# Layer norm of a convolution mixer with shifted moments: five channel groups centred and squared ahead of the sixth

### What does this kernel compute?

```python
def layernorm(x, g, b):
    mu = jnp.mean(xf, axis=-1, keepdims=True)
    xc = xf - mu
    y = xc * lax.rsqrt(jnp.mean(xc * xc, axis=-1, keepdims=True) + EPS)
    return y * g + b

def conv_module(z, buf, dw, dw_b, ln_g, ln_b):
    u = z[..., :CONV_CH] * jax.nn.sigmoid(z[..., CONV_CH:])
    y = lax.conv_general_dilated(u_full, dw, (1,), 'VALID', ...) + dw_b
    y = jax.nn.silu(layernorm(y, ln_g, ln_b))

x = x + jnp.concatenate([mix, mo], axis=-1) @ w_o      # mo: cross-attention into 256 memory tokens
```

### What does the change do?

The six groups are no longer centred on the mean of all 768 channels before they are squared. GpSimd now sums groups 0 to 4. TensorE sums that over the partitions ahead of `taps(5)` into a PSUM pair that is free by then (step `first`), and VectorE makes the mean m0 of those 640 channels in `r0` and subtracts it from groups 0 to 4 and, once it is there, from group 5. The squares of these shifted groups are summed as before, in PSUM banks 0 and 1. Since the shifted groups 0 to 4 sum to zero, the sum of shifted group 5 alone over 768 gives the rest d of the mean (in `rb`), and the variance is the mean of the squares less d squared (`tmp` holds d squared, from ScalarE). Then d is subtracted from all groups: 0, 1, 2 and 5 on VectorE, 3 and 4 on GpSimd. `memory_chunk(1, 2)` moves from before the sums to behind the squares. ScalarE's attention `mixH` and the high part of `C_WO0 + 1` move from before the squares to behind the root.

```diff
--- before.py
+++ after.py
@@ -195,7 +195,7 @@
         STEPS_OF = {"memory_norm": ("squares", "added4", "added2", "added", "sums", "root", "done"),
-                    "layer_norm": ("sums", "mean", "squares", "root"),
+                    "layer_norm": ("first", "sums", "mean", "mean2", "variance", "root"),
                     "queries": ("sums", "root", "normed", "turned", "gained", "spread"),
                     "sample": ("s", "max", "exp", "pv", "o", "oT", "hi", "lo"),
                     "memory": ("s", "max", "exp", "prob", "tr", "pT", "pv", "o", "oT", "hi", "lo")}
@@ -625,26 +625,45 @@
                         dve.wait_ge(ev("consts0_in"), 16)
                         taps(c, SHIFTS * STEPS_P[c], 2)
             taps(KC - 1, SHIFTS * STEPS_P[KC - 1] + 2, W)
+
+
+            def center(c, shift):
+                return nc.vector.tensor_tensor(yc[:, c], yc[:, c], shift[:], ALU.subtract)
+            dve.wait_ge(*step("layer_norm", "first"))
+            link(nc.vector.tensor_scalar(halves(r0[:]), acc(1), 1.0 / (CH - P), None, ALU.mult))
+            for c in range(KC - 1):
+                center(c, r0).then_inc(lny_done, 1)
             lo_to(C_MEM[1] + 2)
             join_taps(KC - 1)
+            dve.wait_ge(y_done, KC)
+            dve.wait_ge(ov_free, len(OV))
+            center(KC - 1, r0).then_inc(lny_done, 1)
             lo_to(C_WO0)
-
-
             dve.wait_ge(*step("layer_norm", "sums"))
             nc.vector.tensor_scalar(halves(rb[:]), acc(2), 1.0 / CH, None, ALU.mult).then_inc(step("layer_norm", "mean")[0], 1)
             dve.wait_ge(*step("layer_norm", "mean"))
-            for c in range(KC):
-                nc.vector.tensor_tensor(yc[:, c], yc[:, c], rb[:], ALU.subtract).then_inc(lny_done, 1)
+            dve.wait_ge(ysq_done, KC)
+            center(0, rb)
+            center(1, rb)
+            dve.wait_ge(ysq_used, KC)
+            dve.wait_ge(*step("layer_norm", "mean2"))
+            nc.vector.scalar_tensor_tensor(out=halves(r0[:]), in0=acc(0), scalar=1.0 / CH, in1=halves(tmp[:, 0]),
+                                           op0=ALU.mult, op1=ALU.subtract).then_inc(step("layer_norm", "variance")[0], 1)
+            center(2, rb)
             lo_to(C_WO0 + 1)
             for hp in range(MP):
                 dve.wait_ge(mo_hi, hp + 1)
                 nc.vector.tensor_tensor(mixL[:, hp], qm[:, hp], mixH[:, hp].bitcast(F32), ALU.subtract).then_inc(mo_lo, 1)
             dve.wait_ge(*step("layer_norm", "root"))
-            link(nc.vector.reciprocal(rb[:], rb[:]))
+            link(nc.vector.reciprocal(r0[:], r0[:]))
             for c in range(KC + 1):
+                if c in (3, 4):
+                    dve.wait_ge(y_summed, KC - 2 + c - 2)
                 if c < KC:
-                    nc.vector.scalar_tensor_tensor(out=yc[:, c], in0=yc[:, c], scalar=vec[:, V_LNG + c:V_LNG + c + 1], in1=rb[:],
+                    nc.vector.scalar_tensor_tensor(out=yc[:, c], in0=yc[:, c], scalar=vec[:, V_LNG + c:V_LNG + c + 1], in1=r0[:],
                                                    op0=ALU.mult, op1=ALU.mult).then_inc(lny_done, 1)
+                if c == 1:
+                    link(center(KC - 1, rb))
                 if c:
                     dve.wait_ge(mixf_done, c)
                     nc.vector.tensor_tensor(mixL[:, MP + c - 1], yc[:, c - 1], mixH[:, MP + c - 1].bitcast(F32),
@@ -1170,23 +1189,32 @@
                 last = nc.scalar.activation(shifted[(KC - 1) % 2][0:LANES, g, :], u_all[LANES * g:LANES * g + LANES, KC - 1, 0:UCOLS], ACT.Copy)
             last.then_inc(ev("first_shift"), 1)
             hi_to(C_MEM[1] + 2)
+
+
+            def y_square(c):
+                act.wait_ge(lny_done, c + 1)
+                if c >= 2:
+                    act.wait_ge(ysq_used, c - 1)
+                nc.scalar.activation(sq[:, c % 2], yc[:, c], ACT.Square).then_inc(ysq_done, 1)
+            y_square(0)
+            y_square(1)
             sample_y(KC - 1)
-
-
+            y_square(2)
+            y_square(3)
+            hi_to(C_MEM[1] + 3)
+            y_square(4)
+            y_square(5)
             hi_to(C_WO0)
-
+            nc.scalar.activation(stat[:, 62:63], stat[:, 63:64], ACT.Sqrt)
+            act.wait_ge(*step("layer_norm", "mean"))
+            nc.scalar.activation(tmp[:, 0], rb[:], ACT.Square).then_inc(step("layer_norm", "mean2")[0], 1)
+            act.wait_ge(*step("layer_norm", "variance"))
+            nc.scalar.activation(r0[:], r0[:], ACT.Sqrt, bias=eps).then_inc(step("layer_norm", "root")[0], 1)
             act.wait_ge(w_used, C_MEM[1] + 3)
             act.wait_ge(ov_free, len(OV))
             for hp in range(MP):
                 nc.scalar.activation(mixH[:, hp], qm[:, hp], ACT.Copy).then_inc(mo_hi, 1)
             hi_to(C_WO0 + 1)
-            for c in range(KC):
-                act.wait_ge(lny_done, c + 1)
-                if c >= 2:
-                    act.wait_ge(ysq_used, c - 1)
-                nc.scalar.activation(sq[:, c % 2], yc[:, c], ACT.Square).then_inc(ysq_done, 1)
-            act.wait_ge(*step("layer_norm", "squares"))
-            nc.scalar.activation(halves(rb[:]), acc(2), ACT.Sqrt, bias=eps, scale=1.0 / CH).then_inc(step("layer_norm", "root")[0], 1)
             for c in range(KC):
                 act.wait_ge(lny_done, KC + c + 1)
                 if c == 0:
@@ -1619,21 +1647,23 @@
             pe.wait_ge(tv_free, len(ENTRIES))
             memory_chunk(1, 0)
             memory_chunk(1, 1)
+            pe.wait_ge(u_done, KC)
+            pe.wait_ge(y_summed, KC - 2)
+            for h in range(2):
+                mm = nc.tensor.matmul(ps[:, 2 + h, 0:HT], ones, rb[:, h * HT:(h + 1) * HT], start=True, stop=True)
+            mm.then_inc(step("layer_norm", "first")[0], 1)
             taps(KC - 1)
-            memory_chunk(1, 2)
-            pe.wait_ge(y_done, KC)
-            pe.wait_ge(ov_free, len(OV))
-            pe.wait_ge(y_summed, KC - 3)
-            for n, src in enumerate((rb[:], yc[:, KC - 2], yc[:, KC - 1])):
-                for h in range(2):
-                    mm = nc.tensor.matmul(ps[:, 4 + h, 0:HT], ones, src[:, h * HT:(h + 1) * HT], start=(n == 0), stop=(n == 2))
-            mm.then_inc(step("layer_norm", "sums")[0], 1)
-            pe.wait_ge(*step("layer_norm", "mean"))
             for c in range(KC):
+                if c == 4:
+                    pe.wait_ge(lny_done, KC)
+                    for h in range(2):
+                        mm = nc.tensor.matmul(ps[:, 4 + h, 0:HT], ones, yc[:, KC - 1, h * HT:(h + 1) * HT], start=True, stop=True)
+                    mm.then_inc(step("layer_norm", "sums")[0], 1)
                 pe.wait_ge(ysq_done, c + 1)
                 for h in range(2):
-                    mm = nc.tensor.matmul(ps[:, 4 + h, 0:HT], ones, sq[:, c % 2, h * HT:(h + 1) * HT], start=(c == 0), stop=(c == KC - 1))
-                mm.then_inc(ysq_used if c < KC - 1 else step("layer_norm", "squares")[0], 1)
+                    mm = nc.tensor.matmul(ps[:, h, 0:HT], ones, sq[:, c % 2, h * HT:(h + 1) * HT], start=(c == 0), stop=(c == KC - 1))
+                mm.then_inc(ysq_used, 1)
+            memory_chunk(1, 2)
             memory_chunk(1, 3)
@@ -1645,7 +1675,7 @@
                                               start=(n == 0 and i == 0), stop=(n == KD - 1 and i == 2))
                 if n == KD - 1:
                     mm.then_inc(w_used, 1)
-            pe.wait_ge(u_done, KC)
+            pe.wait_ge(*step("layer_norm", "root"))
             for j in range(2):
                 pe.wait_ge(lo_done, C_WO0 + j + 1)
                 for n in range(MP):
@@ -2087,15 +2117,18 @@
             pool.wait_ge(kmT_done, 1)
             for c in range(KC):
                 if c == KC - 2:
-                    for n in range(1, c - 1):
+                    for n in range(1, c):
                         sum_y(n)
                 elif c == KC - 1:
-                    sum_y(c - 2)
+                    sum_y(c - 1)
                 if c + 1 < KC:
                     diagonals(c + 1)
             pool.wait_ge(u_done, KC)
             store(out["conv_p"], u_all[:, :, SEQ:SEQ + H], stored0)
             store(out["conv_s"], u_sample[:, :, NQ:NQ + H], stored0)
+            pool.wait_ge(*step("layer_norm", "root"))
+            for c in (3, 4):
+                nc.gpsimd.tensor_tensor(yc[:, c], yc[:, c], rb[:], ALU.subtract).then_inc(y_summed, 1)
             pool.wait_ge(kv_done, 2)
             store(out["mem_kv"][1].rearrange("(t p) n -> p t n", p=P), kvt[1][:], stored0)
```

### What does the profiler show before the change?

How to read it: one execution, slowest core, us unless ns; L and a number is a source line. 1 busy time by engine, 2 the same in 40 slices (tenths; PEclk the granted TensorE clock), 3 DMA queues, 4 the chain that set the end, 5 groups by cost and what they waited for, 6 DMA issues and landing times.

```text
span 910.2 us, 15669 instructions; the slowest of 8 cores (899.4 to 910.2 us)
## 1 busy us (share of the span) xinstructions
PE 866.3 (95%) x6717; PEld 745.1 (82%) x6717; DVE 552.1 (61%) x717; ACT 366.4 (40%) x542; POOL 92.1 (10%) x97
## 2 busy tenths in 40 slices
PE   3998999989999999999999999999999988889998
PEld 3986767569999999999999999999988754445554
DVE  5898767677654444444444434435438875489987
ACT  5643332266532222222222223223445222488775
POOL 0600002200000000000000000001342060000000
PEclk9999999999999999999999999999999997999999
DMA  9643433533433333333232232323859377399993
GB/s 252 181 137 108 134 100 85 102 88 94 116 93 95 93 94 93 89 88 89 91 91 85 81 110 82 89 90 86 286 163 295 107 221 243 118 292 302 334 325 122
DMA packets 38733, 130.74 MB, mean 144 GB/s; under 512 B 6736, under 2 KB 6928, under 8 KB 38408
## 3 DMA queue, kind: packets, MB, share of 16 engines
q1 hardware_dynamic: 34264, 111.61, 40.9%
q0 software_dynamic: 4256, 16.87, 6.7%
q10 hardware_dynamic: 144, 1.25, 0.4%
HBM read 118.45 MB, written 4.75 MB: 135 GB/s over the span
## 4 chain that ended last, share of the span: by engine, by line
PE 76%; DVE 12%; ACT 6%; issue 3%; DMA 1%; another core or an unknown queue 1%; SPq 0%; DVEq 0%; ACTq 0%
PE ps L1430 49%; PE ps L1442 6%; PE ps L1702 5%; PE ps L1644 4%; PE ps L1518 3%; ACT wH L1022 3%; DVE wL L456 3%; DVE rb L743 2%; PE ps L1500 1%; DMA raw<-w_conv 1%; PE ps L1454 1%; PE ps L1858 1%; DVE rb L513 1%; PE ps L1554 1%
## 5 line engine op out<-in xcount | busy, mean ns | idle before, releaser
L456 DVE TENSOR_TENSOR wL<-raw,wH 128x1024 fp32r<-128x1024 f32 (+1 forms) x144 | 175.1, 1219 | 145.8 <-ACT wH L1022 139.7
L1022 ACT ACTIVATE wH<-raw 128x1024 fp32r<-128x1024 f32 (+1 forms) x144 | 148.0, 1032 | 168.6 <-PE ps L1430 141.3
L1430 PE MATMUL ps<-aH,wH 128*128 128x260 f32 x992 | 202.6, 285 | 3.7 <-DVE u_all L540 2.6
L1430 PE MATMUL ps<-aH,wL 128*128 128x260 f32 x992 | 200.5, 284 | 0.0
L1430 PE MATMUL ps<-aL,wH 128*128 128x260 f32 x992 | 200.0, 283 | 0.0
L1430 PEld LDWEIGHTS ps<-aH,wH 128*128 128x128 f32 x992 | 153.7, 189 | 8.4 <-DVE u_all L540 3.4
L1430 PEld LDWEIGHTS ps<-aH,wL 128*128 128x128 f32 x992 | 153.5, 189 | 0.0
L1430 PEld LDWEIGHTS ps<-aL,wH 128*128 128x128 f32 x992 | 153.1, 189 | 0.0
L1430 PE MATMUL ps<-gH,wH 128*128 128x260 f32 x352 | 71.0, 283 | 0.0
L1430 PE MATMUL ps<-gH,wL 128*128 128x260 f32 x352 | 70.7, 282 | 0.0
L1430 PE MATMUL ps<-gL,wH 128*128 128x260 f32 x352 | 70.7, 282 | 0.0
(11 more groups left out here) (365 smaller groups left out, 1293.5 us busy)
## 6 DMA issues: line engine op xcount, KB each, us to landing
raw<-w_gu SPq DMA_DIRECT2D x56, 512.0 KB
raw_late<-w_gu SPq DMA_DIRECT2D x32, 512.0 KB, 8.3
raw<-w_dn SPq DMA_DIRECT2D x24, 512.0 KB
raw<-w_out SPq DMA_DIRECT2D x15, 512.0 KB
raw<-w_conv SPq DMA_DIRECT2D x14, 512.0 KB
raw_late<-w_dn SPq DMA_DIRECT2D x14, 512.0 KB, 11.4
shifted<-u_all SPq DMA_DIRECT2D x88, 72.4 KB, 2.1
raw<-w_mem SPq DMA_DIRECT2D x8, 512.0 KB
```

Source lines behind the costliest of these rows:

```text
L456: nc.vector.tensor_tensor(wL[s][:, 0:size], loaded_at(c)[0], wH[s][:, 0:size].bitcast(F32), ALU.subtract).then_inc(lo_done, 1)
L1022: nc.scalar.activation(wH[s][:, 0:size], source, ACT.Copy).then_inc(hi_done, 1)
L1430: mm = nc.tensor.matmul(ps[:, 2 * slot + h, 0:HT], weights[s][:, w], a[:, k0 + k, h * HT:(h + 1) * HT], start=(first and k == 0 and n == 0 ...
```

### What were the times without the change?

| what | value |
|---|---|
| median of 3 runs | 913.61 us (912.32 to 913.88) |
| the profiled execution, its own time | 912.13 us |
| its span on the slowest core (core 3) | 910.2 us |
| spans of the 8 cores | 899.4 to 910.2 us |
| busy share PE / PEld / DVE / ACT / POOL | 95% / 82% / 61% / 40% / 10% |
| mean granted TensorE clock, core 3 | 0.988 |

### Faster or slower?

The edit hardly moved the run time (+0.32%).

| | before | the change |
|---|---|---|
| median of 20 runs each | 913.27 us (910.8 to 919.55) | 916.1 us (912.71 to 965.29) |
| ratio | | 1.0032, 95% interval 1.0019 to 1.0046 |
| profiled execution, span on its slowest core | 912.13 us, 910.2 (core 3) | 916.67 us, 914.8 (core 0) |

What follows compares the result with a forecast made beforehand. The layer norm's chain of waits on core 3 bounds the kernel there, decided by when the reciprocal starts. Reciprocal 1.2 us later plus 0.8 for TensorE's clock gave +2.0 us, 915.6 us against the 913.61 median; range 912.4 to 918.4.

Steps and rivals of the forecast that it cites:

- The sum `first` ahead of the taps: TensorE's new sum ahead of `taps(5)` makes the taps end 0.88 us later.
- The mean m0, five centrings and the split before the join: VectorE's work from 175.1 to 180.1 us, hidden in the wait for `taps(5)`; uncovered it would cost 3.9 us.
- The late signal: `sample_y(5)` on ScalarE starts 1.84 us after the taps' last matmul and now gates the sixth centring.
- The root: ScalarE's root of the layer norm starts at 191.65 us, 4.2 us earlier than before.
- The queue ahead of the reciprocal: On VectorE, the low part of `C_WO0 + 1` and the attention's `mixL` keep the reciprocal from following the root.
- GpSimd's block: GpSimd's two subtractions from the root on delay VectorE's split of `C_WO0 + 1` by 0.8 us.
- First group: From reciprocal to TensorE's resuming on the first normalized group takes 6.42 us as before, so TensorE resumes at 203.5.
- The clock: A half-clock drop on TensorE's dense stretch behind the second idle time costs 0.8 us, bounds 0 and 1.7.
- The 0.48 us wait: TensorE's wait for the first residual sum before the change, expected to absorb part of a clock drop's cost.
- Nobody is late: Rival, chance 0.27: sample taps signal at once, no clock drop reaches the dense stretch; -0.6 to +0.6 us, 913.6.
- Very late signal: Rival, chance 0.13: 3.36 us lag on the slowest core and the whole 1.7 clock cost; +4.4 us, 918.0.
- Gain kept: Rival, chance 0.10: without split and `mixL` ahead, the reciprocal starts at 191.7, 4.2 earlier; about -3 us, 910.6.

Runs made afterwards that it cites:

- experiments 1: The changed kernel with VectorE's reciprocal ahead of the split of `C_WO0 + 1` and the attention's `mixL`; median 919.73 us against 918.49 before.
- experiment 4: The changed kernel with `memory_chunk(1, 2)` back ahead of the squares and the attention's pieces among them or ahead of the mean; ratio 0.9993 to the kernel before.
- experiment 5: The changed kernel with GpSimd's two subtractions waiting for the attention's second `mixL` instead of the root; median 974.56 us against 973.61 before.
- experiment 3: The changed kernel with nine unused matmuls on TensorE, three ahead of the attention's groups and six behind; ratio 1.0010 to the kernel before.
- experiment 7: The kernel before with unused matmuls between mean and squares: six gave a median of 972.7 us against 973.61, three a ratio of 0.9954.
- sample taps first: The changed kernel with the sample's taps issued ahead of the prompt's in the last channel group; ratio 1.0030 to the kernel before.
- three fillers: The kernel before with three unused matmuls on TensorE between the layer norm's mean and its squares; ratio 0.9954 to the kernel before.
- combined: The changed kernel with attention's pieces among the squares, the sample's last taps ahead of the prompt's, and seven unused matmuls behind the attention's groups; ratio 0.9936 to before.
- experiment 10: The combined kernel with the attention's `mixH` one place earlier on ScalarE and VectorE's split of `C_WO0 + 1` behind the variance; ratio 0.9990 to the kernel before.
- experiment 8: The changed kernel with the reciprocal ahead of the split and `mixL`, the sample's last taps first, and three plus six unused matmuls; ratio 0.9992 to before.
- experiment 6: The changed kernel run again unaltered on another chip; median 976.13 us against 973.61 before.

### Why was the prediction right, and where it was not?

The sign, the mechanism and the range held. By its steps, on the mean of the eight cores:

1. The sum `first` ahead of the taps: +0.88 forecast, the taps start at 6.52 instead of 5.65, +0.87.
2. The mean m0, five centrings and the split before the join: hidden, but only just. On core 0 the split ends at 176.41 and the join starts at 176.44.
3. The late signal: 1.84 us taken, 1.96 in the mean, with 0.06 (core 7) and 4.12 (core 0) at the ends. The second lies outside the bounds of 0.06 to 3.36, and it fell on the slowest core.
4. The root: 4.2 us earlier forecast, 3.7 measured (23.41 from the start of `memory_chunk(1, 0)` was forecast; cores 2 to 4, with lags of 1.5 to 1.8, have 23.08 to 23.53). The mean is spoiled by core 0, whose lag and a drop of the clock among the squares bring it to 27.54; over the other seven it is 23.42.
5. The queue ahead of the reciprocal: right, shown by experiments 1 and 4.
6. GpSimd's block: mis-sized. 0.8 was taken, 0.46 measured (experiment 5), since two subtractions take 2.58 us and not 2.7 to 3.5, and the split starts only 0.3 us (core 0) to 0.6 us (the others) before their end. On cores 0 and 5 it ends 1.08 us behind them, where it takes 1.23 alone: it waited almost to the end of the second. The reciprocal itself: +1.2 forecast, +1.16 measured, and that this fits so well is luck. The root came 0.53 us later than forecast, and the way from root to reciprocal took 4.87 us instead of 5.45: 0.34 by the smaller block and 0.24 by a shorter queue (4.41 us without the block in experiment 5, where 4.65 was forecast). Over the seven cores other than core 0 the reciprocal comes at 28.29, +0.6.
7. First group: 6.42 us taken, 6.47 measured.
8. **The clock: mis-sized, the term that failed.** 0.8 was taken between 0 and 1.7; against experiment 3's 8.65 us the dense stretch is 1.58 longer in the mean, and 0.9 to 2.3 by core. The bound was half of one stretch of 3.4 us; cores 1, 4, 5 and 6 had 6.8 us at 0.50 in one piece, cores 2, 3 and 7 two stretches of 3.4, core 0 one. The 0.48 us wait that was to absorb part is gone from the timelines, filled; the 1.58 is what is left behind it. The two idle stretches were forecast at 3.0 and 4.0 us; the first is 1.6 on core 0 and 2.7 on the others, the second 3.8 on five cores and 2.2 to 2.6 on cores 2, 3 and 7. The Trainium skill (TensorE: Matmul & The Clock Gate, section "HAM oscillation — how this bites in real kernels") says that bursts behind such waits start cold each time. The trace agrees on cores 1 and 4 to 7, where the normalized groups start at 0.50; on cores 0, 2 and 3 they start at 1.00, behind 3.75, 2.55 and 2.23 us of idle time, and the clock falls 0.9 to 1.5 us later. With the whole 1.7 of the upper bound the sum would have been +2.9.

The sum was 1.2 + 0.8 = +2.0; the stage measures 1.16 + 0.05 + 1.58 = +2.8, and the whole time +2.9 (0.0032 of 913.27). Where the last product of the output projection ends, the mean of the cores is still +2.8 (81.80 against 79.00). What the clock does to the difference must be read against the old kernel, which pays too: 1.3 us among its squares (experiment 7). With the clock kept up in both, the residual sum comes at 41.38 before and 43.35 after, +2.0: **the rearrangement loses 2.0 us without any help from the clock.** The attention's `mixH` and the high part of `C_WO0 + 1`, which it moved behind the root and for which VectorE's queue waits, and `memory_chunk(1, 2)`, moved behind the squares, cost more than the early centring saves.

The rivals. *Nobody is late*: core 7 has the lag of that case, with the reciprocal at 27.55 and the residual sum at 43.59, still 0.9 behind the old mean, because the clock fell there too. Cores 5 and 6 of experiment 3 meet both of its conditions (lags of 0.32 and 0.06 us, no drop in the dense stretch), and their residual sums at 42.67 and 42.66 lie on the old mean of 42.72: no change, as this rival says. *Very late signal*: core 0 is that case, with 4.12 us and the reciprocal at 32.44, later than the rival's 198.6 (30.4 from the start of `memory_chunk(1, 0)`). It was the slowest core, and the profiled execution took 916.67 us, 4.5 above 912.13, where this rival says 4.4; the median of the 20 executions lies 2.8 above. The other seven lags are between 0.06 and 2.85 us, and sample taps first takes the wait away. *Gain kept*: needs the queue gone, as written; experiment 4 does it and reaches 0.9993, with the clock 0.9936.

Open: why the signal comes late. And by the ratios the whole time moves more than the stage in two kernels (three fillers: -4.2 us, -1.3 in the stage; combined: -5.8 and -2.6). The smallest gains that their intervals allow, 1.7 and 2.7 us, are close to the stage's. By the medians of all executions the gains are 3.2 and 2.0 us, and nine of the old kernel's 35 times beside them lie at 915.7 to 920.9 us, where neither of the two has one. So what goes beyond the stage's gain is not shown to come from these edits.

### What carries over to other kernels?

Moving a result earlier gives nothing while its consumer's own queue holds other work ahead: here the root came 3.7 us earlier and the division 1.2 us later, and in experiment 10 the same happened again; so list all that stands between producer and consumer on the consumer's engine, with whom each piece waits for. Then look at TensorE's idle times that the new order leaves, since behind each the dense work may run at half clock; a few matmuls without use keep it up, but only as many as end before the real operand is there. Put what signals late ahead of long work, not behind it.

### What did the runs show of the hardware?

- The end of the sample's 64 small matmuls (8 columns, 32 output partitions) reaches ScalarE between 0.06 and 4.12 us after the record of the last one, in the same execution on different cores, while TensorE runs on. The ends of matmul records are modelled, but the prompt's taps of 512 columns in the same instruction form are followed by VectorE's join within 0.07 us on every core of both kernels. Whether the small ones also signal late when the prompt's taps come behind them no run shows, since ScalarE was busy then. What sets the lag was not found.
- The same idle time need not have the same effect. In experiment 8 the granted clock was 0.50 for 3.4 us on cores 0, 3, 4 and 7 behind an idle time of 2.4 us and stayed at 1.00 on cores 1, 2, 5 and 6 behind the same; in the kernel before, it fell on six of eight, behind 2.3 to 2.5 us.
- A VectorE subtraction of two SBUF operands took 1.81 us instead of 0.69 beside GpSimd's, and GpSimd's pair 3.17 instead of 2.58.
- Besides 1.00 and 0.50 the records show a granted clock of 0.8125, in stretches of 15.1 us on cores 4 to 7 of the changed kernel and of 3.8 to 7.1 us on its cores 0 to 3, away from the layer norm, and for 425 us without a break on cores 4 to 7 in experiment 6.
